# Experts' next rows gathered in quarters and turned on VectorE instead of TensorE

## The edit

The rows are stored with their columns sorted: for each token first the first 32 columns of every block of 128, then the second 32, and so on, so that a quarter of a stored row holds 8 pieces of 32 columns. GpSimd sorts them with four copies for each block of 128 tokens and issues the store itself; before, ScalarE issued it, with no copy. The list of tokens takes a way through memory, so that each group of 32 partitions holds the tokens of all 128 slots, and gets four times the token number plus the number of the group. Four gathers of 256 columns replace one of 1024: gather t brings to partition group a the quarter a of the tokens in slots 32t to 32t+31. VectorE then turns the 32x32 blocks of each gathered part into `rows_turned` in SBUF, at tile 10 of an expert and not after tile 16, and the eight turns of TensorE with their PSUM banks are gone. Two pairs of semaphores of the router are merged to make room; the diff of that is left out, as is the new argument of `gather_hi` and `gather_lo` in their call for the second pass.

```diff
@@ -102,7 +102,7 @@
                 ("gate", 2, 0), ("gate", 2, 1), ("up", 2, 0), ("up", 2, 1), ("down", 1, 0), ("down", 1, 1),
                 ("both", 3, 0), ("both", 3, 1), ("down", 2, 0), ("down", 2, 1), ("down", 3, 0))
 
-AT_ROUTE, AT_TURN, AT_NEXT = 3, (4, 10, 16, 18), 16
+AT_ROUTE, AT_TURN, AT_NEXT = 3, (4, 10, 16, 18), 10
 AT_SILU, AT_MUL, AT_EVICT = (2, 6, 12), (4, 8, 14), (5, 11, 17)
 AT_LAST = 18
 AT_COMBINE = (8, 9, 13, 14)
@@ -209,7 +209,10 @@
         G = sb("G", [P, NB, P], F32R)
         GT = sb("GT", [P, SEQ], F32R)
         tok_f = sb("tok_f", [P, NB])
-        slot_tok = sb("slot_tok", [P, EXPERTS], U32)
+        slot_first = sb("slot_first", [P, EXPERTS])
+        slot_part = sb("slot_part", [P, 4, EXPERTS])
+        slot_row4 = sb("slot_row4", [P, 4, EXPERTS], U32)
+        quarter = sb("quarter", [P, 1])
         nth = sb("nth", [P, NB, 2, EXPERTS])
         tok_hot = sb("tok_hot", [P, NB, 2, EXPERTS], F32R)
         place2 = sb("place2", [P, 2, NB, 2])
@@ -218,6 +221,8 @@
         pick_w = sb("pick_w", [P, 2, NB, 2])
         proj_rows = nc.dram_tensor("proj_rows", [SEQ, D], F32, kind="Internal").ap()
         y_rows = nc.dram_tensor("y_rows", [SEQ, D], F32, kind="Internal").ap()
+        list_rows = nc.dram_tensor("list_rows", [P, EXPERTS], F32, kind="Internal").ap()
+        y_parts = y_rows.rearrange("t (a c) -> (t a) c", a=4)
         ye_rows = [None, nc.dram_tensor("ye_rows1", [(EXPERTS - 1) * P, D], F32, kind="Internal").ap(),
                    nc.dram_tensor("ye_rows2", [EXPERTS * P, D], F32, kind="Internal").ap()]
 
@@ -245,6 +250,8 @@
         rows_in, rows_out = Y[:, 0, :], Y[:, 1, :]
         brf = br[:, :, :].rearrange("p r n -> p (r n)")
         spare = [qT[:, :, :].rearrange("p c n -> p (c n)"), kT[:, :, :].rearrange("p h n -> p (h n)")]
+        rows_turned = spare[0].rearrange("p (k n) -> p k n", k=KD)
+        y_part = [rows.rearrange("p (a c) -> p a c", a=4) for rows in spare]
         aT_dense = brf[:, 0:4096].rearrange("p (u s k n) -> p u s k n", u=2, s=2, k=4)
 
         ps = ctx.enter_context(nc.psum_tensor("ps", [P, 8, 512], F32))
...
@@ -596,11 +603,33 @@
                     pool.tensor_tensor(pooled[:, g, :], mean[:, 16:], upool[:, g, 16:], ALU.subtract
                                        ).then_inc(pooled_ready, 1)
 
+            def store_parts(b):
+
+                pool.wait_ge(y_ready, 2 * (NB * NTH_Y[4] + b) + 2)
+                for a in range(4):
+                    ins = pool.tensor_copy(y_part[b][:, a].rearrange("p (k j) -> p k j", k=KD),
+                                           Y[:, b, :].rearrange("p (k a j) -> p k a j", k=KD, a=4)[:, :, a])
+                chain(ins)
+                pool.dma_start(y_rows[b * P:(b + 1) * P, :], spare[b]
+                               ).then_inc(y_stored, 16)
+
             def rows_of(s, i):
 
-                pool.indirect_dma_start(rows_in, None, y_rows[:, :],
-                                        bass.IndirectOffsetOnAxis(slot_tok[:, i:i + 1], 0)
-                                        ).then_inc(rows_landed[s], 16)
+                for part in range(4):
+                    pool.indirect_dma_start(rows_in[:, part * 256:(part + 1) * 256], None, y_parts[:, :],
+                                            bass.IndirectOffsetOnAxis(slot_row4[:, part, i:i + 1], 0)
+                                            ).then_inc(rows_landed[s], 16)
+
+            def move_lists(s):
+
+                pool.wait_ge(slots_ready[s], 1)
+                pool.dma_start(list_rows[:, :], slot_first[:, :]).then_inc(lists_moved, 16)
+                pool.wait_ge(lists_moved, 80 * (s - 1) + 16)
+                for a in range(4):
+                    pool.dma_start(slot_part[a * 32:(a + 1) * 32, :, :],
+                                   list_rows.rearrange("(t i) e -> i t e", t=4)).then_inc(lists_moved, 16)
+                pool.wait_ge(lists_moved, 80 * s)
+                chain(pool.tensor_scalar(slot_row4[:, :, :], slot_part[:, :, :], quarter[:, 0:1], None, ALU.add))
 
             def store_rows(s, i):
 
@@ -623,7 +652,7 @@
 
                 pool.sem_inc(down_free[s], 1)
                 pool.sem_inc(rows_free[s], 1)
-                pool.wait_ge(slots_ready[s], 1)
+                move_lists(s)
                 if s == 2:
                     rows_of(s, 0)
                 for e in range(EXPERTS - 1):
@@ -639,6 +668,8 @@
             for l in range(DEPTH):
                 for n in range(3):
                     if l and n == 2:
+                        for b in range(NB):
+                            store_parts(b)
                         pool.wait_ge(y_stored, 16 * NB)
                         pool.wait_ge(turned, 28)
                         experts(1)
...
@@ -746,11 +777,6 @@
                     ins = act.activation(wts[:, b, 1:2], wts[:, b, 0:1], ACT.Exp, scale=rstd[:, b:b + 1])
                 ins.then_inc(route_step, 1)
                 act.activation(nmx[:, 0, 0:1], power[:, :], ACT.Silu)
-
-            def store_y(b):
-
-                act.wait_ge(y_ready, 2 * (NB * NTH_Y[4] + b + 1))
-                act.dma_start(y_rows[b * P:(b + 1) * P, :], Y[:, b, :]).then_inc(y_stored, 16)
 
             def proj_out_of(b):
 
@@ -805,12 +831,13 @@
                                 wait_product(act, b, NB - 1, gu_done, f + 1, t0 + gate_tile(f) + 1)
                                 act.activation(sg[:, b, :], ps[:, 4 + b, :], ACT.Silu).then_inc(silu_ready[0], 1)
 
-            def gather_hi(s, half, n, bank=2):
+            def gather_hi(s, half, n, bank=None):
 
                 act.wait_ge(gathered[s], n + half + 1)
-                act.activation(xe[:, 0, 4 * half:4 * half + 4, :],
-                               ps[:, bank + half, :].rearrange("p (k n) -> p k n", k=4), ACT.Copy
-                               ).then_inc(xe_hi[s], 1)
+                ks = slice(4 * half, 4 * half + 4)
+                rows = (rows_turned[:, ks, :] if bank is None else
+                        ps[:, bank + half, :].rearrange("p (k n) -> p k n", k=4))
+                act.activation(xe[:, 0, ks, :], rows, ACT.Copy).then_inc(xe_hi[s], 1)
 
             def expert(s, t0, i, last):
 
...
@@ -1258,14 +1283,25 @@
             def take_lists(s):
 
                 dve.wait_ge(route_done[s], 1)
-                dve.tensor_copy(slot_tok[:, :], ps[:, 4, SEQ:SEQ + EXPERTS]).then_inc(slots_ready[s], 1)
-
-            def gather_lo(s, half, n, bank=2):
+                dve.tensor_scalar(slot_first[:, :], ps[:, 4, SEQ:SEQ + EXPERTS], 4.0, None, ALU.mult
+                                  ).then_inc(slots_ready[s], 1)
+
+            def turn_rows(s, n):
+
+                dve.wait_ge(rows_landed[s], 64 * n)
+                for part in range(4):
+                    ins = dve.transpose(rows_turned[:, :, part * 32:(part + 1) * 32],
+                                        rows_in[:, part * 256:(part + 1) * 256].rearrange("p (k j) -> p k j", k=KD))
+                ins.then_inc(gathered[s], 2)
+
+            def gather_lo(s, half, n, bank=None):
 
                 dve.wait_ge(xe_hi[s], n + half + 1)
                 ks = slice(4 * half, 4 * half + 4)
-                dve.tensor_tensor(xe[:, 1, ks, :], ps[:, bank + half, :].rearrange("p (k n) -> p k n", k=4),
-                                  xe[:, 0, ks, :].bitcast(F32), ALU.subtract).then_inc(xe_lo[s], 1)
+                rows = (rows_turned[:, ks, :] if bank is None else
+                        ps[:, bank + half, :].rearrange("p (k n) -> p k n", k=4))
+                dve.tensor_tensor(xe[:, 1, ks, :], rows, xe[:, 0, ks, :].bitcast(F32), ALU.subtract
+                                  ).then_inc(xe_lo[s], 1)
 
             def dense(t0):
 
@@ -1311,6 +1347,8 @@
                 for j in range(BODY_TILES):
                     if last and s == 1 and j == 1:
                         build_g()
+                    if j == AT_NEXT and not last:
+                        turn_rows(s, s + i)
                     if j in AT_MUL:
                         f = AT_MUL.index(j)
                         dve.wait_ge(silu_ready[s], f + 1 + i * (LAST_F + 1))
...
@@ -1397,6 +1435,7 @@
                     for t in range(2):
                         split_lo(BODY_TILES + t, stream=2)
                 if s == 2:
+                    turn_rows(s, 1)
                     for half in range(2):
                         gather_lo(s, half, 0)
                 if s == 1:
...
@@ -1918,15 +1959,6 @@
                                         start=b + k == 0, stop=b + k == NB)
                 ins.then_inc(route_done[s], 1)
 
-            def turn_rows(s, n):
-
-                pe.wait_ge(rows_landed[s], n)
-                for k in range(KD):
-                    ins = pe.transpose(ps[:, 2 + k // 4, k % 4 * P:(k % 4 + 1) * P],
-                                       rows_in[:, k * P:(k + 1) * P], ident[:, :])
-                    if k % 4 == 3:
-                        ins.then_inc(gathered[s], 1)
-
             def first_rows():
 
```

(24 more changed lines are left out.)

## The program it belongs to

```python
def swiglu(h, w_gu, w_down, d_ff):
    gu = h @ w_gu
    return (jax.nn.silu(gu[..., :d_ff]) * gu[..., d_ff:]) @ w_down

def moe_ffn(h, w_router, w_gu, w_down):          # D_FF_EXPERT = 1792
    ht = h.reshape(B * S, D)                     # 256 x 1024
    logits = (ht @ w_router).astype(jnp.float32)
    top_vals, top_idx = lax.top_k(logits, TOP_K)
    top_w = jax.nn.softmax(top_vals, axis=-1)
    combine = jnp.sum(jax.nn.one_hot(top_idx, N_EXPERTS, dtype=jnp.float32) * top_w[..., None], axis=1)
    out = jnp.zeros((B * S, D), jnp.float32)
    for e in range(N_EXPERTS):
        y = swiglu(ht, w_gu[e], w_down[e], D_FF_EXPERT)
        out = out + combine[:, e:e + 1] * y.astype(jnp.float32)
    return out.astype(h.dtype).reshape(B, S, D)
...
# in the trunk, layer 1
h = rms_norm(x, norm_ffn_g[1])
x = x + moe_ffn(h, moe_router[0], moe_w_gu[0], moe_w_down[0])
```

## Where the time went without the edit

| | before |
|---|---|
| median time, three runs | 1213.28 us (1212.49 to 1213.40) |
| profiled execution | 1212.57 us, its span 1210.8 us |
| PE busy | 1197.9 us (99%) |
| DVE busy | 889.4 us (73%) |
| ACT busy | 718.0 us (59%) |
| POOL busy | 110.3 us (9%) |
| granted TensorE clock, mean | 0.998 of full speed |
| first gather issued on GpSimd (from the timeline) | 695.67 us |
| first expert's products begin (from the timeline) | 695.01 us |

### Profiler output for the unedited kernel

The page is one execution under the profiler, slowest core; times in us unless marked ns, Lnnn a source line. Parts: engine busy times, 40 slices in busy tenths (PEclk is TensorE's granted clock), DMA queues, the critical chain, the costliest instruction groups (busy, mean ns, idle before and its releaser), DMA issues.

```text
span 1210.8 us, 15393 instructions
## 1 busy us (share of the span) xinstructions
PE 1197.9 (99%) x6003; PEld 999.4 (83%) x6003; DVE 889.4 (73%) x827; ACT 718.0 (59%) x688; POOL 110.3 (9%) x134
## 2 busy tenths in 40 slices
PE   9999999999999999999999999999999999999997
PEld 7997788888888887998788888888888888888876
DVE  5877755654444558667756788998888888888996
ACT  6447434534434337436634577777777777777765
POOL 3720000200000001330000000000000000000301
PEclk9999999999999999999999999999999999999999
DMA  9955455765555555655555499999999999999970
GB/s 334 327 204 171 151 174 172 246 206 178 201 177 193 189 174 174 191 174 174 162 172 184 150 354 372 388 372 391 377 389 381 389 382 388 380 390 379 392 287 35
DMA packets 152185, 318.59 MB, mean 263 GB/s; under 512 B 5976, under 2 KB 41072, under 8 KB 152128
## 3 DMA queue, kind: packets, MB, share of 16 engines
q1 hardware_dynamic: 147360, 302.28, 71.2%
q0 software_dynamic: 4480, 14.51, 3.2%
q10 hardware_dynamic: 288, 1.05, 0.3%
HBM read 310.99 MB, written 6.82 MB: 262 GB/s over the span
## 4 chain that ended last, share of the span: by engine, by line
PE 92%; DVE 4%; ACT 3%; issue 1%; POOLq 0%; POOL 0%; DVEq 0%; ACTq 0%
PE ps L1981 24%; PE ps L1726 17%; PE ps L1728 17%; PE ps L1727 17%; PE ps L1968 11%; DVE split L1073 2%; ACT split L672 1%; PE ps L1948 1%; PE ps L1742 1%; PE ps L2084 1%; PE ps L1793 1%; PE ps L1853 1%; PE ps L1925 1%; PE ps L1804 0%; PE ps L1763 0%
## 5 line engine op out<-in xcount | busy, mean ns | idle before, releaser
L1073 DVE TENSOR_TENSOR split<-raw,split 128x2048 fp32r<-128x2048 f32 x271 | 621.8, 2299 | 199.0 <-ACT split L672 196.8
L672 ACT ACTIVATE split<-raw 128x2048 fp32r<-128x2048 f32 x274 | 525.2, 1918 | 256.9 <-PE ps L1728 186.0
L1981 PE MATMUL ps<-split,br 128*128 128x512 f32 x1344 | 317.4, 392 | 0.5 <-DVE split L1073 0.3
L1981 PEld LDWEIGHTS ps<-split,br 128*128 128x128 f32 x1344 | 249.5, 188 | 54.9 <-DVE split L1073 2.0
L1726 PE MATMUL ps<-split,hT 128*128 128x512 f32 (+1 forms) x600 | 234.7, 391 | 0.8 <-DVE split L1073 0.4
L1728 PE MATMUL ps<-split,hT 128*128 128x512 f32 (+1 forms) x600 | 230.4, 384 | 0.0
L1727 PE MATMUL ps<-split,hT 128*128 128x512 f32 (+1 forms) x600 | 230.4, 384 | 0.0
L1968 PE MATMUL ps<-split,hT 128*128 128x512 f32 x672 | 159.6, 392 | 0.1
L1968 PEld LDWEIGHTS ps<-split,hT 128*128 128x128 f32 x672 | 124.8, 188 | 28.0 <-issue 1.7
L1726 PEld LDWEIGHTS ps<-split,hT 128*128 128x128 f32 x600 | 112.8, 188 | 27.4 <-issue 3.2
L1728 PEld LDWEIGHTS ps<-split,hT 128*128 128x128 f32 x600 | 112.8, 188 | 22.6
(11 more groups left out here) (292 smaller groups left out, 973.4 us busy)
## 6 DMA issues: line engine op xcount, KB each, us to landing
raw<-moe_w_gu_dram SPq DMA_DIRECT2D x96, 1024.0 KB
raw<-moe_w_down_dram SPq DMA_DIRECT2D x56, 1024.0 KB
raw<-w_in_dram SPq DMA_DIRECT2D x45, 1024.0 KB
raw<-ffn_w_gu_dram SPq DMA_DIRECT2D x28, 1024.0 KB
raw<-moe_w_gu_dram SPq DMA_DIRECT2D x32, 512.0 KB
raw<-ffn_w_down_dram SPq DMA_DIRECT2D x14, 1024.0 KB
raw<-w_branch_dram SPq DMA_DIRECT2D x12, 1024.0 KB
raw<-w_out_dram SPq DMA_DIRECT2D x8, 1024.0 KB
```

Source lines behind the costliest of these rows:

```text
L672: act.activation(buffer(t, 0), raw[:, t % RAW, :], ACT.Copy).then_inc(hi, 1)
L1073: dve.tensor_tensor(buffer(t, 1), raw[:, t % RAW, :], buffer(t, 0).bitcast(F32), ALU.subtract).then_inc(lo, 1)
L1981: ins = pe.matmul(ps[:, 5 if kind == "up" else 4, :], xe[:, sl, 4 * part + k, :], slot(t, sr, 512)[:, k, :], start=part + k + m == 0, stop ...
```

## A guess before measuring

The prediction took TensorE, without idle time in the experts, as the bound: 1213.3 - 5.6 (turns removed) + 0.7 (TensorE waiting) + 0.5 (first expert) = 1208.9 us, 8 times in 10 within 1205 to 1215.

## On the chip

About level: a run takes 0.34% more time than it did.

The changed kernel is slower: 1216.70 us (median of 7 runs, 1215.79 to 1218.62) against 1212.90 us (7 runs of the kernel before). The ratio is 1.0034, with a 95% interval of 1.0023 to 1.0045.

A forecast was written before the change was run, and what follows sets the result against it.

The forecast's parts named there:

- TensorE bounds the experts and gets back 0.80 us for each set of turns: In the experts TensorE has no idle time; eight turns leaving it save 0.80 us in each of seven experts, 5.6 us.
- Four turns cost VectorE about 1.7 us and fit into a slack of 1.8 us: Ahead of one split in every expert, VectorE's four added turns take 1.7 us and just fit the 1.8 us slack.
- the 0.1 us allowed per expert: TensorE waiting allowed in each expert because VectorE's turns just fit, 0.7 us in all.
- Four gathers are in time at tile 10: In an expert, gathers begun at 824.29, issued 2.21 us each, land by 839.7, ahead of VectorE's slot at 845.2.
- the forecast's way to be slower: Gathers not overlapping, 4 x 8.8 = 35.2 us, some 14 us late in six experts, near 1290 us; slower overall: 0.18.
- Only the first expert is tight, because its lists first go through memory and back: about 0.5 us expected there: In the first expert, the lists' way through memory and back before the gathers was expected to add about 0.5 us.
- A late row costs what it is late: In six experts, rows some 14 us late from gathers that don't overlap would bring the time near 1290 us.
- The weights might not follow a shorter expert: In the experts DMA moves 382 GB/s; 1.3% shorter asks about 387; if weights can't follow, nothing gained: a fifth.

## Review

### Why the prediction was wrong

The main cause of the measured outcome: in the first expert VectorE waited 5.99 us for the gathered rows, because the turns were put at tile 10, before the rows could be there, and the split of the next weight tile stood behind the turns, so TensorE stood still for 5.33 us. With nothing but that first turn moved three tiles later, the kernel took 1209.0 us in place of 1216.7; with all turns at tile 16, the place before the change, it took 1207.8 us. The kernel before takes 1213 us. So the change is a gain of 4 us with the first turn moved and of 5 us with all turns at tile 16, and one wait made of it a loss of 4.

- *TensorE bounds the experts and gets back 0.80 us for each set of turns.* Right. The experts from the third to the seventh take 59.12 us each, not 59.93: 0.81 us.
- *Four turns cost VectorE about 1.7 us and fit into a slack of 1.8 us.* Right in the steady experts: four take 1.42 us, and TensorE is busy for 60.00 of 60 us behind them, so not even the 0.1 us allowed per expert was lost. A single turn shows 412 ns, a product of the same 256 elements 418 ns. The Trainium skill, in "Vector Engine (DVE) Microarchitecture Reference", section "3.8 The reshape front-end and per-opcode configuration", says that the transposing array keeps up one element per cycle and lane. No run here shows a rate per cycle; the trace shows that a turn was as dear as the product whose price the forecast took. In the second expert the fit failed: that expert, in which other small work of VectorE stands at the same place (a likely cause, not tried by itself), takes 61.12 us with the turns at tile 10 and 60.07 us with them at tile 16.
- *Four gathers are in time at tile 10.* Right for every expert but the first. They overlap: in the first expert issues are 2.6 to 3.1 us apart, and the last has landed 7.5 us after the start of its issue, so the forecast's way to be slower (four in series, 8.8 us each) did not come about.
- *"Only the first expert is tight, because its lists first go through memory and back: about 0.5 us expected there."* This is the step that failed: the wait was named, but the chain in front of it was not added up. The term put at 0.5 us measured some 7 us: the first expert takes 66.51 us, and 59.38 us with only its turn moved (7.7 us by medians). The chain runs: second half of the store issued at 694.52, landed by 700.14; list written, 704.80; read back, 712.39; the group's number added, 714.75; four gathers issued by 725.53; landed 730.71. VectorE stood ready at 724.71, 6.0 us too early. Sending the list waited for the store, 5.08 us, though it did not need it. Taking the lists' way through memory out (which fetches other tokens' rows, with the same bytes) let the first gather start at 706.63 and brought the time to 1208.8 us. The Trainium skill, in "DMA: Bandwidth & Descriptors", section "Anatomy of one DMA — SWDGE (gpsimd) path", gives about 2.0 us for a small transfer of GpSimd, which would make an estimate of 4 us for one there and one back. Here, with 353 GB/s of transfers moving from 700.14 to 712.39 us, GpSimd waited 4.1 us for the write and 5.4 us for the four reads: the measurement decides.
- *A late row costs what it is late (the forecast's way to be slower took 14 us in each of six experts for some 80 us).* It costs more. TensorE stood still for 5.33 us; then its granted clock read 0.50, the lower of its two levels (1.2 of 2.4 GHz), and 24 products took 7.31 us where 5.64 were taken with the clock held up. Filling the wait with useless products, the wait itself unchanged at 6.05 us, brought the time from 1216.7 to 1214.4 us with the clock at 1.00. The Trainium skill, in "TensorE: Matmul & The Clock Gate", section 'Part 1: The HAM clock gate (the "warmup" mystery)', says that the engine's pulses are halved when it has been idle; the trace agrees, with 0.50 from 732 to 736 us.
- *The weights might not follow a shorter expert.* They do: from 870 to 1110 us DMA moves 389 to 390 GB/s, and no split waits for a transfer.

Added up: five experts at -0.81, the second at +0.47, and the first at +6.61 (7.36 us more for the three tiles around the stop, of which about 1.7 are the lower clock, less 0.8 for the turns that left TensorE) give +3.0 us. The medians differ by 3.8 us; the profiled execution is the quickest of the seven of the changed kernel.

### What to carry to other kernels

When work moves to an engine that also feeds the critical one in program order, look at the first round of the loop by itself: add up, link by link, when its data arrives, since the steady rounds, where the producer has a whole period, say nothing of it. A late input holds up all that stands behind it in the engine's program, even if only work without hurry needs it, so put such work as late as its consumer allows, or behind the urgent item; here three tiles were worth 7.7 us. And price a stop of TensorE above its length where the granted clock drops behind it.

### What the runs showed of the hardware that was not expected

- One stop of TensorE, 5.33 us long from about 729 us, was enough for the granted clock to read 0.91 from 728 to 732 us, 0.50 in the next 4 us and 0.74 in the 4 us after; with products running through the wait it stayed at 1.00.
- One write of 4 KB to memory and four reads of 4 KB back took 12.25 us from the first issue to the point where the numbers could be used (700.14 to 712.39 us), with 353 GB/s moving beside them.
- GpSimd's times scatter: the profile shows the add over 128x32 numbers at 2.08 us in the changed kernel and at 0.39 us in the one in which TensorE worked through the wait.
